# RWKV-7 stage of a hybrid decoder kernel: eleven blocks made one, another order of work, and GpSimd left with the inverses

## What was changed

- `rwkv_step` no longer opens a block. It returns five functions, one for each engine, and what each semaphore will have counted in it (`made_here`); `rwkv_stage` calls them in one `nc.Block()`. All waits are `n0.x + k`, with n0 the sum of the earlier steps. There is one set of semaphores, cleared once at the end; the clearing per step is gone, and a step waits for single counts of the step before.
- GpSimd keeps the inverses (and zeroing). The four products are VectorE's, in the list: `gains`, `gained_keys`, `rated`, `zeds`.
- TensorE does the chunk products of i first, with the key transposes between them, then the left merge, half of projection 0, the right merge, the second value transposes, the other half.
- Values are transposed for two chunks at once, and copied once for the two. Banks: products in PQ and PT/PS, keys in PU and PR, values in a projection bank and PQ[0]; the two projection banks change roles from step to step.
- LT and the input block have two buffers. SyncE issues the load of block e + 1 behind the strips' load, ahead of the wait for the inverse. VectorE normalises it in the loop of the step before its use; block 0 is normalised in the prefix stage.
- In steps 0 and 1 the lists differ: `previous(5)` stands ahead of `exps`, and so on.
- The table of tanh is no longer loaded by hand in each step, only once.

```diff
@@ gla_prefix_stage, vector
+                        dve.wait_ge(d_rb, 16)
+                        for k in range(KT):
+                            nc.vector.scalar_tensor_tensor(xb[:, k, :], xb[:, k, :], ne[:, k:k + 1], rsB[:, FRONT - 1:BLK + FRONT], ALU.mult, ALU.mult)
@@ rwkv_stage
-                sets = [sems_of(c1, *(x + str(y) for x in names.values())) for y in range(2)]
-                for s in range(NPB + 4):
-                    rwkv_step(s, B, Zs[s % 2], Zs[1 - s % 2])
-                for _, clear in sets:
-                    clear()
+                made, clear = sems_of(c1, *names.values())
+                for s in range(NPB + 4):
+                    parts, made_here = rwkv_step(s, B, Z, Counts(**count))
+                    steps.append(parts)
+                    for x, m in made_here.items():
+                        count[x] += m
+                with nc.Block() as block:
...
+                    @block.scalar
+                    def _(act):
+                        tables(act, SIGMOID_TANH)
+                        for s in steps:
+                            s.scalar(act)
...
+                clear()
@@ rwkv_step
-            PA, PAS = (PQ, (PR, PU)), (banks2[1], banks2[3])
+            PA, PAS = (PQ, (PT, PS)), (banks2[1], banks2[2])
+            PV = (PJ[(step + 1) % 2], PQ[0])
+            def pj(j):
+                return PJ[(j + step) % 2]
@@ sync
+                if step + 1 < OWNB:
+                    if step:
+                        sp.wait_ge(s_proj, n0.s_proj)
+                    sp.dma_start(B["xb"][(step + 1) % 2], A["xp"][:, :, (step + 1) * BLK + FRONT - 1:(step + 2) * BLK + FRONT]).then_inc(xb_loaded, 16)
@@ tensor
+                def products(x):
+                    q, own = ITEMS[x]
+                    if x == 0:
+                        pe.wait_ge(v_z, n0.v_z)
+                        pe.wait_ge(v_zb, n0.v_zb)
+                        pe.wait_ge(v_K, n0.v_K)
+                        pe.wait_ge(v_max, n0.v_max)
+                        pe.wait_ge(v_bv, n0.v_bv)
+                        pe.wait_ge(a_vt, n0.a_vt)
+                    elif x == 1:
+                        pe.wait_ge(v_Sn, n0.v_Sn)
+                    else:
+                        pe.wait_ge(v_A, n0.v_A + x - 1)
...
+                if c is None:
+                    project(0)
+                if i is not None:
+                    products(0)
+                    if ni > 1:
+                        products(1)
+                    turn_keys(0)
+                    if ni > 1:
+                        turn_keys(1)
+                        products(2)
+                    turn_values(0)
+                    if ni > 1:
+                        products(3)
+                        turn_keys(2)
+                        turn_keys(3)
+                if c is not None:
+                    merge_left()
+                if i is not None:
+                    for x in range(min(4, ni), len(ITEMS)):
+                        products(x)
+                if c is not None:
+                    project(0, FIRST)
+                    merge()
+                if i is not None and ni > 1:
+                    turn_values(1)
+                if c is not None:
+                    project(0, LAST)
@@ scalar, steps 0 and 1 (the other list keeps its order)
+                        pend = [(previous, 1), (previous, 2), (sigmoids, 0), (sigmoids, 1), (previous, 3), (previous, 4), (sigmoids, 2), (sigmoids, 3),
+                                (squared,), (previous, 5), (exps,), (previous, 6), (key_norm,), (previous, 7), (previous, 8)]
@@ vector
+                def gains():
+                    dve.wait_ge(s_ssq, n0.s_ssq + 2)
+                    for u in range(RU):
+                        nc.vector.tensor_scalar(t0[:, :, u, :], aa[:, :, u, :], par[:, u, R_KA:R_KA + 1], B["omm"][:, u, 2:3], ALU.mult, ALU.add).then_inc(v_ga, 1)
+                def gained_keys():
+                    dve.wait_ge(v_ga, n0.v_ga + RU)
+                    nc.vector.tensor_tensor(t0[:], kx[:], t0[:], ALU.mult).then_inc(v_km, 1)
+                def rated():
...
+                    nc.vector.tensor_tensor(aa[:], t1[:], aa[:], ALU.mult).then_inc(v_ba, 1)
+                def zeds():
...
+                    nc.vector.tensor_tensor(Zp, t1[:], sg[:], ALU.mult).then_inc(v_z, 1)
...
-                        pend = [(mix, 1), None, (mix, 2), None, None, (mix, 3), None, (mix, 4), None, (sums,), (own_r,), None,
-                                (clamp,), None, (mix, 5), (mix, 6), None, (unit_keys,), None, (keys,), (mix, 7), None, (turn,), (rates,), None, (mix, 8), None]
+                    if c is None:
+                        pend = [(mix, 1), (mix, 2), (mix, 3), (mix, 4), (sums,), (mix, 5), (clamp,), (gains,), (mix, 6), (gained_keys,), (unit_keys,), (rated,), (mix, 7),
+                                (normalise, 0, KT), (keys,), (rates,), (zeds,), (mix, 8), (turn,)]
+                    else:
+                        pend = [(normalise, 0, 2), (mix, 1), None, (normalise, 2, 4), (mix, 2), None, None,
+                                (normalise, 4, 6), (mix, 3), None, (normalise, 6, 8), (mix, 4), None, (sums,), (own_r,), None,
+                                (clamp,), (gains,), None, (mix, 5), (gained_keys,), (mix, 6), None, (unit_keys,), None,
+                                (keys,), (rated,), (mix, 7), None, (rates,), (zeds,), None, (turn,), (mix, 8), None]
@@ gpsimd
-                    zero(other.values())
-                    if e is not None:
-                        pool.wait_ge(v_max, 2)
...
-                        nc.gpsimd.tensor_tensor(Zp, t1[:], sg[:], ALU.mult).then_inc(p_z, 1)
```

More of the change, by code:

```diff
@@ L19 @@
+from collections import namedtuple
 from contextlib import ExitStack
@@ L621, in rwkv_step @@
                 Zq = B["Zs"] if c == SAMPLE else B["Zc"][c % 2]
[L622 removed]
+                BKT, VT, L2, XT, LT = (B[x][c % 2] for x in ("BKT", "VT", "L2", "XT", "LT"))
                 MR = B["MR4"] if c == OWNB else B["MR1"]
@@ L868, in _ @@
-                        pe.wait_ge(v_R, q + 1)
-                        for u, h in TILES4:
-                            lo, hi = halves[u % 2]
-                            a = at(u, h)
-                            mm = nc.tensor.matmul(PR[lo:hi, 256 + a:256 + a + C], XT[lo:hi, q * 4 + (u // 2) * 2 + h, :], B["R"][q % 2][lo:hi, a:a + C],
-                                                  start=True, stop=True, skip_group_check=True)
-                        mm.then_inc(s_U, 1)
-                        if e is not None:
-                            project(2 + 2 * q, MOST if q == NCH - 1 else range(KT))
@@ new lines, in products, with turn_keys @@
+                            o = y * P + col(u)
+                            mm = nc.tensor.matmul(PA[x % 2][h][lo:hi, o:o + C], src[hl:hh, q, u, :],
+                                                  Rt[hl:hh, u, r0:r0 + C] if own else Zi[hl:hh, q, u, :], start=True, stop=True, skip_group_check=True)
+                    mm.then_inc(s_A, 1)
+                def turn_keys(q):
+                    if q >= 2:
+                        pe.wait_ge(a_bt, n0.a_bt + q - 1)
+                    else:
+                        pe.wait_ge((v_R, v_U)[q], (n0.v_R, n0.v_U)[q])
+                        pe.wait_ge(a_Y, n0.a_Y)
+                    dst = (PU, PR)[q % 2]
+                    for x, src in enumerate((Bi, Ki)):
+                        for g in range(RU // 2):
+                            mm = nc.tensor.matmul(dst[:, x * 256 + g * P:x * 256 + (g + 1) * P], src[:, q, 2 * g:2 * g + 2, :].rearrange("p u t -> p (u t)"), ident,
+                                                  start=True, stop=True, is_transpose=True, skip_group_check=True)
+                    mm.then_inc(s_tr, 1)
@@ new lines, in turn_values @@
+                def turn_values(x):
+                    if x:
+                        pe.wait_ge(v_A, n0.v_A + 2 * ((len(ITEMS) - 1) // 2) + 1)
+                    else:
+                        pe.wait_ge(v_mix, n0.v_mix)
+                        if step == SAMPLE + 1:
+                            pe.wait_ge(gla_kept, JO)
+                    for y, q in enumerate(range(2 * x, min(2 * x + 2, ni))):
+                        for g in range(RU // 2):
+                            mm = nc.tensor.matmul(PV[x][:, y * 256 + g * P:y * 256 + (g + 1) * P], Vi[:, q, 2 * g:2 * g + 2, :].rearrange("p u t -> p (u t)"), ident,
+                                                  start=True, stop=True, is_transpose=True, skip_group_check=True)
+                    mm.then_inc(s_tr, 1)
@@ new lines, in merge_left, with merge @@
+                            mm = nc.tensor.matmul(PR[lo + INV:lo + C, x * INV:(x + 1) * INV], LT[lo:lo + INV, x, INV:C], XA[lo:lo + INV, x, :],
+                                                  start=True, stop=True, skip_group_check=True)
+                    mm.then_inc(s_T1, 1)
+                def merge():
+                    pe.wait_ge(a_T1, n0.a_T1 + 2)
```

(21 more changed lines are left out.)

1026 lines of the change are left out of this document (519 added, 507 removed).

## The computation

```
xm = p + (p_prev - p) * mu          # token shift; r, k, v, decay lora, a lora
decay = exp(-exp(-softplus(-(w0 + tanh(xw) @ w_up)) - 0.5))
a = sigmoid(a0 + xa @ a_up)
kk = k * k_k;  kk = kk / max(norm(kk), 1e-12)
k = k * (1 + (a - 1) * k_a)
S = S * decay + (S @ -kk) (kk * a)^T + v k^T ;  y = S @ r      # position by position
```

## Where the time went without the edit

| | |
|---|---|
| Median of three runs | 1103.44 us (1103.13 to 1105.84) |
| The profiled execution: its own time | 1103.74 us |
| Its span (slowest core, core 5) | 1101.8 us (the cores: 1092.1 to 1101.8) |
| TensorE busy, share of the span | 949.3 us, 86% |
| VectorE / ScalarE / GpSimd busy | 475.5 / 342.0 / 334.9 us |
| Mean granted TensorE clock of that core | 0.925 |
| RWKV stage in the timeline | about 183 to 831 us |

### One profiled run, no edit

The page is one execution under the profiler, slowest core; times in us unless marked ns, Lnnn a source line. Parts: engine busy times, 40 slices in busy tenths (PEclk is TensorE's granted clock), DMA queues, the critical chain, the costliest instruction groups (busy, mean ns, idle before and its releaser), DMA issues. The chain is left out here.

```text
span 1101.8 us, 20470 instructions; the slowest of 8 cores (1092.1 to 1101.8 us)
## 1 busy us (share of the span) xinstructions
PE 949.3 (86%) x8566; PEld 720.7 (65%) x8566; DVE 475.5 (43%) x997; ACT 342.0 (31%) x734; POOL 334.9 (30%) x659
## 2 busy tenths in 40 slices
PE   4998999888798997979798797888986898997896
PEld 3554557666676776767586675566764676775775
DVE  1232342333535445362645637332125311799742
ACT  2334322525233242522434233242014202221131
POOL 0000001228467281845828166270710000000003
PEclk9998999989798998989999999998987589998899
DMA  8498010020212112021210133133017285000001
GB/s 263 150 326 300 1 34 1 1 68 1 65 23 59 30 18 71 1 59 30 47 42 14 18 116 79 49 106 78 21 26 241 104 270 222 3 3 6 1 1 39
DMA packets 88928, 82.32 MB, mean 75 GB/s; under 512 B 64610, under 2 KB 81028, under 8 KB 87172
## 3 DMA queue, kind: packets, MB, share of 16 engines
q1 hardware_dynamic: 86388, 72.09, 22.3%
q10 hardware_dynamic: 2448, 8.91, 2.6%
HBM read 74.41 MB, written 6.58 MB: 74 GB/s over the span
## 5 line engine op out<-in xcount | busy, mean ns | idle before, releaser
L718 PE MATMUL bank<-block_lora_state,projection_weights 128*128 128x257 f32 x1008 | 245.2, 395 | 14.7 <-DVE vx L1060 12.6
L718 PEld LDWEIGHTS bank<-block_lora_state,projection_weights 128*128 128x128 f32 x1008 | 191.5, 195 | 51.4 <-DVE vx L1060 14.0
L1227 POOL TENSOR_TENSOR It<-IL,X 128x126 f32<-128x126 f32 (+22 forms) x279 | 105.6, 378 | 191.8 <-DMA IL<-tmp_LX 170.6
L1230 POOL TENSOR_TENSOR X<-X,It 128x126 f32<-128x126 f32 (+22 forms) x279 | 118.1, 423 | 21.9
L944 ACT ACTIVATE tmp<-bank,rpar 128x256 f32<-128x256 f32 x64 | 29.5, 471 | 173.0 <-PE bank L718 172.9
L1758 DVE SCALAR_TENSOR_TENSOR work<-work,ccw 128x256 f32<-128x256 f32 x192 | 76.8, 479 | 0.0
L753 PE MATMUL bank<-Hm,projection_weights 128*128 128x293 f32 (+1 forms) x272 | 73.4, 422 | 1.7 <-ACT work L969 1.0
L290 PE MATMUL bank<-Wkg,xT 128*128 128x272 f32 x224 | 62.4, 436 | 10.2 <-DMA xT<-in_xp 9.3
L1060 DVE SCALAR_TENSOR_TENSOR work<-bank,omm,tmp 128x256 f32<-128x256 f32 x32 | 15.5, 484 | 116.9 <-ACT tmp L944 116.9
L753 PEld LDWEIGHTS bank<-Hm,projection_weights 128*128 128x128 f32 (+1 forms) x272 | 49.8, 188 | 18.7 <-issue 4.3
L290 PEld LDWEIGHTS bank<-Wkg,xT 128*128 128x128 f32 x224 | 45.7, 210 | 23.7 <-DMA xT<-in_xp 9.3
(11 more groups left out here) (313 smaller groups left out, 1583.8 us busy)
## 6 DMA issues: line engine op xcount, KB each, us to landing
projection_weights<-in_w_gla ACTq DMA_DIRECT2D x17, 512.0 KB
Wc<-in_w_odd SPq DMA_DIRECT2D x5, 1536.0 KB, 19.6
block_lora_state<-in_xp SPq DMA_DIRECT2D x7, 1028.0 KB, 5.7
xk<-in_xt SPq DMA_DIRECT2D x6, 1024.0 KB, 10.3
xT<-in_xp SPq DMA_DIRECT2D x6, 1024.0 KB, 12.6
projection_weights<-in_w_rk SPq DMA_DIRECT2D x1, 4608.0 KB, 26.3
IL<-tmp_LX SPq DMA_DIRECT2D x18, 256.0 KB, 3.8
projection_weights<-in_w_odd SPq DMA_DIRECT2D x1, 4608.0 KB, 29.1
```

Source lines behind the costliest of these rows:

```text
L718: mm = nc.tensor.matmul(PJ[j % 2][:, 0:nproj], W[:, j, k * P:(k + 1) * P], rhs[:, k, :], start=(k == 0), stop=(k == KT - 1))
L1227: nc.gpsimd.tensor_tensor(It[:, 0:mc, 0:w], IL[:, j:j + 1, j + 1:INV].to_broadcast([P, mc, w]), X2[:, 0:mc, j:j + 1].to_broadcast([P, mc, ...
L1230: nc.gpsimd.tensor_tensor(X2[:, 0:mc, j + 1:INV], X2[:, 0:mc, j + 1:INV], It[:, 0:mc, 0:w], ALU.add).then_inc(p_inv, 1)
```

## A guess before measuring

TensorE, busy 86% of the span, was taken as the bound, losing idle and low-clock time. From 1103.74 us, terms of -6.0, -24.3, -4.9, -6.8 and -1.8 (together -43.8) gave 1060 us; range 1050 to 1076, more than 8 in 10.

## Timing with the edit

Change in run time: -3.9%.

The changed kernel takes **1060.51 us** (1058.87 to 1064.56, 4 runs), the kernel before 1103.29 beside it (4 runs). The ratio is 0.9613, 95% interval 0.9582 to 0.9644: 42.8 us less. Some executions of a kernel on all eight cores, whatever the kernel, are several per cent longer, with a lower granted clock on one die or on both, and totals are compared between executions without that. The profiled execution took 1064.56 us, its slowest core (0) spans 1062.7 us; the cores run from 1045.1 to 1062.7. Over eight cores the stage, to the first product of the next one, had a median of 647.1 us (644.4 to 647.9) and has 606.0 (599.2 to 606.8): 41.1 of the 42.8 us were won there.

A forecast was written before the change was run, and what follows sets the result against it.

The forecast's parts named there:

- steps 0 and 1: First two steps, no state loop to hide in: loop of step 2 starts at 297.7 instead of 303.73 us, -6.0.
- the full steps: Loop of step 2 to loop of step 6: four steps take 236.2 us instead of 260.5, -24.3.
- the end of the stage: After loop 6: -4.9 us to loop 7, -6.8 to loop 8, -1.8 for steps 8 to 10 and last clearing.
- Part 1: GpSimd products to VectorE: TensorE's 2.8 us stall for the Us copy goes, +0.55 us ahead of the third state update.
- Part 2: One block, running counts: no barrier (2.5 us) or low clock (2.0); step start 13.95 us instead of 17.26.
- Part 3: Moved input load, normalising, tanh table and strip chain are covered; strip chain has 54 us of room, 5 to 7 spare.
- The wait for the bonus: Start of step 7: first products must wait for the bonus in their bank, costing 1.9 us.
- B: Rival: pauses left in the new step start still lower the clock, 2.0 us in seven steps: 1074 us; chance 0.14.
- C: Rival: VectorE late with Z and rates, first products 2 us later in six steps: 1072 us; chance 0.11.
- E: Rival: strip chain carries the steps, step 69 us, six steps of +10 us: 1120 us, slower; chance 0.04.
- F: Rival: counts wait for the whole previous step, so the barrier stays in other form: 1077 to 1086 us; chance 0.05.
- D: Rival: inverse of step 1 undisturbed (-4 us) and half the start's waits hidden (-8): 1048 us; chance 0.08.

The follow-up runs named there:

- pool_products: Changed kernel with gains, gained keys, rated and Z back on GpSimd behind its inverse: 1087.5 us on a slower-running chip; stage 13.2 us longer, step 2.24.
- turn_next: Changed kernel with the turn moved behind the second kept product of the next step: 1052.1 us, ratio 0.9525 to the kernel before.
- blocks_again: Changed kernel with each step in its own block again, scalar table loaded: 1110.6 us on a slower-running chip; stage 25.3 us longer, step 3.3.
- combo: Changed kernel with later turn, three-part projection 0, early gained keys, and next step's products before normalising in steps 0 and 1: 1046.48 us, ratio 0.9465.
- blocks_pool: Changed kernel with eleven blocks again and the four products back on GpSimd: 1124.0 us on a slower-running chip; stage 646.2 us, 40.2 longer.
- split_gained: Changed kernel with projection 0 cut into 2, 3 and 3 products and gained keys made right behind the gains: 1055.08 us, ratio 0.9550.

## Looking back

### Why the prediction was right, and where its terms were off

**The total.** 1060 was forecast, 1060.5 measured. That is closer than its terms were, and luck: by the medians of the cores steps 0 and 1 gave 4.0 us where 6.0 were forecast, the full steps 26.7 (24.3), the end of the stage 10.4 (13.5), in sum 41.1 of 43.8, and the other 1.7 us of the measured 42.8 lie outside the stage.

**Part 1** (the products). The 2.8 us stall before Us is gone, the price ahead of the third state update is 0.4 to 0.5 us (+0.55 forecast). VectorE is busy 33 us a step (34 forecast). In pool_products 2.24 us a step come back, nearly the 2.81 - 0.55 of this part; but that the sizes meet is in part luck, since in the new order the time stands at three places and not ahead of the copy of Us. That GpSimd slows VectorE's product is shown there: 3.25 us against 1.21.

**Part 2** (the one block). The start takes 13.60 us (13.95), the loop 44.82 (45.1), the step 58.4 (59.05). The third products' wait was put at 1.2 and is 1.1; turn_next shows that it was the turn that stood ahead. The wait for ScalarE's last key copy was put at 0.6 and is 0.8. The 0.45 for Z does not occur: VectorE had made Z in time. The low clock went with the barrier, and came back with it in blocks_again, at 1.5 us a step where 2.0 were put for it.

**Part 3** (covered moves). Right for the strip chain: the turn waits for no load, and the chain from the strips' issue to the last add took 41.9 us. Right for TensorE too, which waits for no load in a full step, but not for VectorE: it waits 3.4 to 6.0 us in each for the input block. The page of the changed kernel gives these loads a median of 8.4 us from issue to landing, that of the kernel before 5.7. The cover was thinner than the prediction put it, and combo used it up. blocks_pool shows that the moves bring nothing by themselves.

**Steps 0 and 1: the term that was too large.** Forecast -6.0, measured -3.0 on core 0 and -4.0 as median of the cores. On core 0, counted from the stage's start, the strips were kept 1.0 us later than forecast (231.69 - 181.52 = 50.2, forecast 49.2), and from there to the turn's start it took 283.98 - 231.69 = 52.3 us where 50.5 were forecast; the last part, turn to loop, was 13.0 (12.8). The first of these is the clock: on core 0 and two others the first products of step 1 ran at about 0.64 of the full clock, on the other five at 1.00, and these five kept their strips at 48.7, 0.5 us ahead of the forecast. So the term that was mis-sized is the length of the chain from the strips to the turn. By the median of the cores it is 52.2 us, where the kernel before has 46.7 and the forecast put 4 on top. The inverse grew by 5.0 against the kernel before (35.1 against 30.1 us) and by 4.5 against pool_products; from the issue of the strips' load to the first step of the inverse it takes 5.4 us where it took 4.7, now with the 1 MB of the input block issued right behind it, and 4.4 us from the inverse's end to the issue of the next load where it took 3.6; only the last part, from that issue to the turn, is 1.0 shorter. Which part of these 1.5 us is the block's load was not tried. The 0.85 us that the prediction took for each product isn't what the add it cites gives (2.45 - 0.42 = 2.0, beside the scan); it is close to the measured (35.1 - 30.6) / 5 = 0.9.

**Full steps.** Four of them gave 26.7 us by the medians of cores (24.3 forecast), since each is the 0.6 us shorter that Part 2 shows.

**From loop 6 to the end.** -10.4 by medians (266.8 to 256.4), forecast -13.5 (4.9 + 6.8 + 1.8). On core 0 the way to loop 7 gave 6.2 and the next 5.8, but the rest, forecast at -1.8, took 0.6 more. The wait for the bonus was put at 1.9 us, once; it is 3.0 ahead of step 7's loop and 3.2 ahead of the next, since the turn stands ahead of its read on VectorE:
```profile
579.54 1.43 DVE L1288 STREAM_TRANSPOSE XA<-XT 32x512 f32<-32x512 f32 x2
...
581.52 0.49 DVE L1370 TENSOR_TENSOR rstd_r_residual<-bank,vx 128x128 f32<-128x128 f32 x2
```
With the turn moved the two waits are 1.5 and 1.9 us, and the step from left merge 6 to 7 becomes 1.3 us shorter (60.9 against 62.1). The very last steps are where the forecast has its largest miss: from loop 8 to the next the median is 62.7 us and was 60.9, with about the same idle. On core 0 the same 734 matmuls are busy for 55.3 us at a granted clock of 0.96, and were for 53.7 at 1.00. What lowers the clock there was not tried and stays open.

**Rivals.** B (clock falls at the new pauses) is out in full steps: 1.00 over 1.1 and 0.8 us of idle. C (VectorE late for Z) is out in full steps too; in step 1 TensorE waits 10.0 us for Z, beside the inverse chain. E is out: the turn waits for no load, whose issue ended at 455.5, 5 us ahead of it; F is out since no PEq wait is left; blocks_again is what F would have looked like, 1086 by its stage, the upper end that F was given. D's first half (inverse undisturbed) did not happen; its second half did in part, later, by turn_next and split_gained. On the rule weighed: the trace agrees with the Trainium skill (SBUF — State Buffer, Who interferes with whom) that a VectorE instruction with two SBUF inputs and a GpSimd instruction that reads SBUF exclude each other. Here 7 against 2 such meetings are 35.1 against 30.1 to 30.8 us for the inverse.

### What to carry to other kernels

A barrier between the steps of a software pipeline costs its idle time and then the low clock behind it, here 2.9 and 1.5 us a step, and in the two steps that fill the pipeline 8 us more, since there TensorE waits until the other engines have passed. Once it is gone, order each engine's queue by who waits: a copy or transpose whose user comes last (the turn) belongs behind those whose users are waiting already; moving it was worth 12 us of the stage, nearly as much as taking the products off GpSimd (13). A wait of another engine that costs nothing yet deserves a look too: VectorE's wait for the input block grew into the next bound as soon as the steps were 2 us shorter. To see which part of a large change pays, undo the parts singly and together in the new kernel and compare steps of its trace core by core, not totals.

### What was not expected

The pauses did not act on the clock by their length alone. Ahead of the first products of step 1 TensorE has the same two pauses on all eight cores of the changed kernel, 2.3 us, then 3.7 us of a projection, then 2.4 us. Behind them the granted clock is 0.64 on three cores and 1.00 on five, in the same execution. Cores 0 and 1 (columns as in the earlier trace rows):
```profile
225.70:230.20 4.50, 4.50 (x107) 4.15 (x108) 2.01 (x6) 1.19 (x2) 0.00 (x0) 0.64 0.00 0
```
```profile
225.10:229.60 4.50, 4.50 (x145) 3.96 (x146) 2.93 (x9) 1.68 (x3) 0.00 (x0) 1.00 0.02 4
```
It costs those three cores 1.5 us until their strips are kept. In full steps the clock stays at 1.00 behind idle times of 1.13 and 0.83 us. In pool_products, behind 1.09 us with 0.41 shortly ahead, the chunk products take 0.72 us and not 0.41 in the first full step of core 0, while two steps that follow have 1.6 and 1.1 us there and run at 1.00. What decides between them was not tried.
